# Moving layer two's memory products and one convolution chunk between engines in a two-layer hybrid decoder

**Trace summary.** The page is one execution under the profiler, slowest core; times in us unless marked ns, Lnnn a source line. Parts: engine busy times, 40 slices in busy tenths (PEclk is TensorE's granted clock), DMA queues, the critical chain, the costliest instruction groups (busy, mean ns, idle before and its releaser), DMA issues.

```text
span 1663.1 us, 21922 instructions
## 1 busy us (share of the span) xinstructions
PE 1564.7 (94%) x7654; PEld 1318.9 (79%) x7654; DVE 1298.5 (78%) x1531; ACT 1072.4 (64%) x1376; POOL 54.4 (3%) x91
## 2 busy tenths in 40 slices
PE   7999999997996698799999999999999999999996
PEld 7898888886975586688888788888888888887884
DVE  5855444454799555598999999999899999899996
ACT  5645444443453554477777777777778778777774
POOL 1100000000000000003000000000000000000100
PEclk9999999998998899799999999999999999999998
DMA  9535445553621334597999999999999999999992
GB/s 372 196 133 190 177 177 202 180 199 111 224 84 57 108 127 181 197 370 290 365 375 372 367 373 374 387 378 360 373 377 376 374 373 376 374 378 364 412 392 89
DMA packets 66731, 465.02 MB, mean 280 GB/s; under 512 B 7392, under 2 KB 7536, under 8 KB 12528
## 3 DMA queue, kind: packets, MB, share of 16 engines
q1 hardware_dynamic: 62160, 447.98, 70.4%
q0 software_dynamic: 4240, 15.21, 2.4%
q10 hardware_dynamic: 272, 1.05, 0.2%
HBM read 458.44 MB, written 5.78 MB: 279 GB/s over the span
## 4 chain that ended last, share of the span: by engine, by line
PE 57%; issue 35%; DVE 5%; POOL 1%; ACT 1%; DMA 0%; POOLq 0%; DVEq 0%; ACTq 0%
PE ps L310 54%; DVE buf_b L1061 2%; PE ps L1443 1%; DVE w_lo L294 1%; PE ps L1275 1%; POOL stat L401 0%; PE ps L1549 0%; PE ps L1509 0%; POOL row L371 0%; ACT w_hi L287 0%; DVE buf_c L972 0%; DMA buf_c<-x_rows,slot_row 0%; POOL stat L398 0%; DVE buf_b L934 0%; PE ps L1541 0%
## 5 line engine op out<-in xcount | busy, mean ns | idle before, releaser
L294 DVE TENSOR_TENSOR w_lo<-raw,w_hi 128x1024 fp32r<-128x1024 f32 x838 | 982.5, 1220 | 210.6 <-ACT w_hi L287 209.9
L287 ACT ACTIVATE w_hi<-raw 128x1024 fp32r<-128x1024 f32 x838 | 842.7, 1056 | 343.7 <-PE ps L310 336.1
L310 PE MATMUL ps<-w_hi,xt_hi 128*128 128x512 f32 x1584 | 627.2, 396 | 7.5 <-DVE xt_lo L1093 5.9
L310 PE MATMUL ps<-w_lo,xt_hi 128*128 128x512 f32 x1584 | 619.6, 391 | 0.0
L310 PE MATMUL ps<-w_hi,xt_lo 128*128 128x512 f32 x1584 | 618.2, 390 | 0.0
L310 PEld LDWEIGHTS ps<-w_hi,xt_hi 128*128 128x128 f32 x1584 | 298.5, 188 | 70.0 <-issue 10.7
L310 PEld LDWEIGHTS ps<-w_lo,xt_hi 128*128 128x128 f32 x1584 | 298.3, 188 | 63.8
L310 PEld LDWEIGHTS ps<-w_hi,xt_lo 128*128 128x128 f32 x1584 | 298.8, 189 | 60.1
L310 PE MATMUL ps<-w_hi,hn_hi 128*128 128x512 f32 (+1 forms) x272 | 104.5, 384 | 3.1 <-DVE hn_lo L840 1.7
L310 PE MATMUL ps<-w_lo,hn_hi 128*128 128x512 f32 (+1 forms) x272 | 104.2, 383 | 0.0
L310 PE MATMUL ps<-w_hi,hn_lo 128*128 128x512 f32 (+1 forms) x272 | 104.1, 383 | 0.0
(11 more groups left out here) (224 smaller groups left out, 953.4 us busy)
## 6 DMA issues: line engine op xcount, KB each, us to landing
raw<-stream SPq DMA_DIRECT2D x419, 1024.0 KB, 6.8
row<-rows POOLq DMA_DIRECT2D x10, 512.0 KB, 4.8
y_rows<-buf_b POOLq DMA_DIRECT2D x7, 512.0 KB, 9.0
buf_b<-mem SPq DMA_DIRECT2D x1, 1024.0 KB, 5.1
res<-x SPq DMA_DIRECT2D x1, 1024.0 KB, 17.0
buf_c<-mem SPq DMA_DIRECT2D x1, 1024.0 KB, 5.1
buf_a<-stream SPq DMA_DIRECT2D x1, 1024.0 KB, 6.8
buf_v<-stream SPq DMA_DIRECT2D x1, 1024.0 KB, 9.0
```

What stands on the lines that cost most here:

```text
L287: nc.scalar.activation(w_hi[:, r % SPLIT, o], source(u, early)[:, o], ACT.Copy).then_inc(s_hi, 1)
L294: ins = nc.vector.tensor_tensor(w_lo[:, r % SPLIT, o], source(u, early)[:, o], w_hi[:, r % SPLIT, o].bitcast(F32), ALU.subtract)
L310: mm = nc.tensor.matmul(out_ap, lhs, rhs, start=start and i == 0, stop=stop and i == 2)
```

**Old kernel.**

- time, median of 3 (range): 1667.35 us (1666.97 to 1667.87)
- profiled execution: its own time / span: 1664.96 us / 1663.1 us
- busy: TensorE / VectorE / ScalarE: 94% / 78% / 64% of the span
- granted TensorE clock over the span: 0.975

**Computes.**

```python
def conv_module(h, ...):
    a = h @ pw1_w + pw1_b                       # 1024 -> 2048
    u = a[..., :D] * jax.nn.sigmoid(a[..., D:])
    v = depthwise_causal_conv(u, dw_w, 31 taps) + dw_b
    v = jax.nn.silu(layer_norm(v, ln_g, ln_b))  # over the 1024 channels
    return v @ pw2_w + pw2_b
def mem_cross_attention(h, mem_n, wq, wkv, wo):
    q = h @ wq
    kv = mem_n @ wkv                            # keys, then values; needs only mem
    ...                                         # 4 heads, softmax
    return o @ wo
for i in range(2):
    x = x + rms_norm(mixer(rms_norm(x)))        # layer 1: pooling, layer 2: conv_module
    x = x + rms_norm(mem_cross_attention(rms_norm(x), mem_n, ...))
    x = x + rms_norm(ffn(rms_norm(x)))          # layer 1: dense SwiGLU, layer 2: top-2 of 8 experts
```

**Patch.** The unit `k1d` goes ahead of `pw1` in the stream, and its product behind the last down product of the dense block; the memory tokens are loaded again and turned (`mem_again`) ahead of the last two down products. The value units are cut in two pairs: one half of `v1a` is multiplied between the sums for the mean and the sums of squares, the other between those and `pw2`; `v1b` is multiplied after `pw2`. TensorE makes three of the convolution chunks (5, 6, 7), VectorE five, in one pair and one group of three, four taps in place of three per `pw1` unit. The means start with TensorE's chunks.

```diff
--- before.py
+++ after.py
@@ -42,15 +42,15 @@
 EPS = 1e-6
 NB = S // P
 NC = D // P
-PE_CHUNKS = (6, 7)
+PE_CHUNKS = (5, 6, 7)
 DIAGS = 16
-GROUPS = ((0, 1), (2, 3), (4, 5))
+GROUPS = ((0, 1), (2, 3, 4))
 UNIT = 2048
 HALF = UNIT // 2
 RING = 6
 STASH = 4
 SPLIT = 3
-TAPS_PW1, TAPS_KV = 3, 6
+TAPS_PW1 = 4
 NT = 512
 STEPS = F // NT
 PER_STEP = 6
@@ -71,8 +71,8 @@
 _at = 0
 U = {}
 for _name, _n in (("k0", 4), ("v0a", 2), ("pool", 1), ("v0b", 2), ("q0", 4), ("k1a", 1), ("o0", 4), ("k1b", 1), ("ffn", 4),
-                  ("k1c", 1), ("ffn_rest", PER_FFN - 4), ("pw1", 8), ("k1d", 1),
-                  ("v1", 4), ("pw2", 4), ("q1", 4), ("o1", 4), ("moe", E * PER_FFN)):
+                  ("k1c", 1), ("ffn_rest", PER_FFN - 4), ("k1d", 1), ("pw1", 8), ("v1a", 2), ("pw2", 4), ("v1b", 2),
+                  ("q1", 4), ("o1", 4), ("moe", E * PER_FFN)):
     U[_name] = _at
     _at += _n
 UNITS = _at
@@ -93,9 +93,9 @@
 
 STAT = {n: i for i, n in enumerate(("mem", "mix0", "post_mix0", "xa0", "post_xa0", "ffn0", "post_ffn0", "mix1",
                                     "post_mix1", "xa1", "post_xa1", "ffn1", "post_ffn1"))}
-TURN = {n: i for i, n in enumerate(("mem", "mix0", "xa0", "ffn0", "mix1", "mem_again", "xa1", "ffn1"))}
+TURN = {n: i for i, n in enumerate(("mem", "mix0", "xa0", "ffn0", "mem_again", "mix1", "xa1", "ffn1"))}
 XN = {n: i for i, n in enumerate(("mem", "mix0", "mix1"))}
-XT = {n: i for i, n in enumerate(("mem", "pooled", "xa0", "o0", "ffn0", "mix1", "mem_again", "z", "xa1", "o1", "ffn1",
+XT = {n: i for i, n in enumerate(("mem", "pooled", "xa0", "o0", "ffn0", "mem_again", "mix1", "z", "xa1", "o1", "ffn1",
                                   "gather"))}
 RES = {n: i for i, n in enumerate(("mix0", "xa0", "ffn0", "mix1", "xa1"))}
 POST = {n: i for i, n in enumerate(("post_mix0", "post_xa0", "post_ffn0", "post_mix1", "post_xa1", "post_ffn1"))}
@@ -233,6 +233,10 @@
 
             return (pool_b, pool_c)[c // 2 % 2][:, c, PAD:PAD + S]
 
+        def conv_bank(n):
+
+            return ps[:, (6, 7, 5)[n], 0:S]
+
         def gain(name, c):
             return col[:, COL[name] + c:COL[name] + c + 1]
 
@@ -325,9 +329,9 @@
                 if n == SPLIT:
                     sp.dma_start(res[:, :, :], x[0].rearrange("(b p) d -> p b d", p=P)).then_inc(s_in, 16)
                 load(sp, unit(n), n)
-                if n == U["pw1"] + RING - 1:
-                    sp.wait_ge(s_turn, NC * (TURN["mix1"] + 1))
-                    sp.dma_start(tok_c, mem[0].rearrange("(b p) d -> p b d", p=P)).then_inc(s_mem2, 16)
+                if n == U["k1d"] - RING:
+                    sp.wait_ge(s_sq, NB * (STAT["ffn0"] + 1))
+                    sp.dma_start(tok_b, mem[0].rearrange("(b p) d -> p b d", p=P)).then_inc(s_mem2, 16)
 
             def sp_units(i0, i1, p=0):
 
@@ -547,13 +551,6 @@
                     act.wait_ge(s_used, n0 + c // 2 + 1)
                     nc.scalar.copy(dst[:, c, :], ps[:, 4 + c % 4, 0:S]).then_inc(s_mine, 1)
 
-            def values_out(n0):
-                for n in range(2):
-                    ahead(n0 + 2 * n + 1 + SPLIT)
-                    act.wait_ge(s_used, n0 + 2 * n + 2)
-                    for b in range(NB):
-                        nc.scalar.copy(buf_v[:, b, n * NT:n * NT + NT], y_ps[:, b, n, :]).then_inc(s_vc, 1)
-
             def half_values_out(name, n, bank0):
 
                 act.wait_ge(s_used, U[name] + 2)
@@ -569,8 +566,8 @@
             def attention(layer):
                 n0 = U[f"q{layer}"]
                 high = (hnh, xth)[layer]
-                ahead(n0 + (1, SPLIT)[layer])
-                chunks_out(f"xa{layer}", f"xa{layer}", (0, 4)[layer], high)
+                ahead(n0 + 1)
+                chunks_out(f"xa{layer}", f"xa{layer}", 0, high)
                 ahead(n0 + SPLIT)
                 statistics(f"xa{layer}", res, tok_b, f"mix{layer}")
                 chan_result(chan_a, s_qc, n0)
@@ -694,15 +691,29 @@
                 for d in range(2):
                     f = unit(U["ffn_rest"] + 6 * d)
                     step(2 * i + (1 + d), (1 + d) % 2, (f[0] + 2 * i, f[1]), False, True)
-            at[0] = U["pw1"]
-            ahead(U["pw1"] - 1 + SPLIT)
-            act.wait_ge(s_used, U["pw1"])
+            at[0] = U["k1d"]
+            ahead(U["k1d"] + 1)
+            chunks_out("mem_again", "mem", 4, hnh)
+            ahead(U["k1d"] + 2)
+            act.wait_ge(s_used, U["k1d"])
             statistics("post_ffn0", y_tok, tok_b, banks=True)
+            ahead(U["k1d"] + SPLIT)
+            key_pair_out("k1d", 6, 4)
             ahead(U["pw1"] + SPLIT)
 
 
             statistics("mix1", res, tok_b, "ffn0")
             chunks_out("mix1", "mix1")
+
+            def diagonals(i0, i1):
+
+                for i in range(i0, i1):
+                    if i >= DIAGS:
+                        act.wait_ge(s_dused, i - DIAGS + 1)
+                    nc.scalar.activation(diags[:, i % DIAGS, :], ident[:, :], ACT.Copy, scale=gain("dw_w", i % TAPS * NC + PE_CHUNKS[i // TAPS])
+                                         ).then_inc(s_diag, 1)
+
+            diagonals(0, DIAGS)
             for c in range(NC):
                 ahead(U["pw1"] + c + 1 + SPLIT)
                 act.wait_ge(s_used, U["pw1"] + c + 1)
@@ -710,29 +721,14 @@
                     act.wait_ge(s_u, c - 1)
                 nc.scalar.activation(sg_glu[:, c % 2, :], ps[:, 5 + 2 * (c % 2), 0:S], ACT.Sigmoid,
                                      bias=gain("pw1_b", NC + c)).then_inc(s_sg, 1)
-            chunks_out("mem_again", "mem", 0)
-
-            def diagonals(i0, i1):
-
-                for i in range(i0, i1):
-                    if i >= DIAGS:
-                        act.wait_ge(s_dused, i - DIAGS + 1)
-                    nc.scalar.activation(diags[:, i % DIAGS, :], ident[:, :], ACT.Copy, scale=gain("dw_w", i % TAPS * NC + PE_CHUNKS[i // TAPS])
-                                         ).then_inc(s_diag, 1)
-
-            diagonals(0, DIAGS)
-            ahead(U["k1d"] + 1 + SPLIT)
-            key_pair_out("k1d", 6, 4)
-            act.wait_ge(s_u, NC)
-            values_out(U["v1"])
-            ahead(U["pw2"] + SPLIT)
-            diagonals(DIAGS, TAPS * len(PE_CHUNKS))
             for n, c in enumerate(PE_CHUNKS):
+                diagonals(max(DIAGS, TAPS * n + DIAGS), min(TAPS * len(PE_CHUNKS), TAPS * (n + 1) + DIAGS))
                 act.wait_ge(s_dused, TAPS * (n + 1))
-                nc.scalar.activation(chan_b[:, c, :], ps[:, 6 + n, 0:S], ACT.Identity, bias=gain("dw_b", c)).then_inc(s_cb, 1)
+                nc.scalar.activation(chan_b[:, c, :], conv_bank(n), ACT.Identity, bias=gain("dw_b", c)).then_inc(s_cb, 1)
             for c in range(NC):
                 act.wait_ge(s_xc, c + 1)
                 nc.scalar.activation(chan_c[:, c, :], chan_b[:, c, :], ACT.Square).then_inc(s_vq, 1)
+            ahead(U["pw2"] + 2)
             act.wait_ge(s_ln, 2)
             nc.scalar.activation(ln_row[:, 1, :], ps[:, 5, 0:S], ACT.Sqrt, scale=1.0 / D, bias=eps[:, 0:1]).then_inc(s_vs, 1)
             for c in range(NC):
@@ -741,9 +737,12 @@
                                      ).then_inc(s_z, 1)
                 nc.scalar.activation(xth[:, c, :], chan_b[:, c, :], ACT.Silu, scale=gain("ln_g", c), bias=gain("ln_b", c)
                                      ).then_inc(s_xth, 1)
+            act.wait_ge(s_u, NC)
+            half_values_out("v1a", 0, 6)
             ahead(U["pw2"] + 3 + SPLIT)
             statistics("post_mix1", tok_a, tok_c, made=(s_p2, 1))
-            ahead(U["pw2"] + 4 + SPLIT)
+            ahead(U["v1b"] + SPLIT)
+            half_values_out("v1b", 1, 6)
             attention(1)
 
 
@@ -861,8 +860,8 @@
             def attention(layer):
                 n0 = U[f"q{layer}"]
                 high, low = ((hnh, hnl), (xth, xtl))[layer]
-                ahead(n0 + (1, SPLIT)[layer])
-                chunks_rest(f"xa{layer}", f"xa{layer}", (0, 4)[layer], high, low)
+                ahead(n0 + 1)
+                chunks_rest(f"xa{layer}", f"xa{layer}", 0, high, low)
                 ahead(n0 + SPLIT)
                 root_inverse(f"xa{layer}")
 
@@ -1023,9 +1022,11 @@
                 for d in range(2):
                     f = unit(U["ffn_rest"] + 6 * d)
                     step(2 * i + (1 + d), (1 + d) % 2, (f[0] + 2 * i, f[1]), False, True)
-            at[0] = U["pw1"]
-            ahead(U["pw1"] - 1 + SPLIT)
-            dve.wait_ge(s_used, U["pw1"])
+            at[0] = U["k1d"]
+            ahead(U["k1d"] + 1)
+            chunks_rest("mem_again", "mem", 4, hnh, hnl)
+            ahead(U["k1d"] + 2)
+            dve.wait_ge(s_used, U["k1d"])
             add_to_residual("post_ffn0", y_tok, 5, tok_c)
 
 
@@ -1069,12 +1070,7 @@
                 gated_unit(c)
                 if c >= 2:
                     taps(TAPS_PW1)
-            chunks_rest("mem_again", "mem", 0)
-            for n in range(U["k1d"] + SPLIT, U["pw2"]):
-                taps(TAPS_KV)
```

(49 more changed lines are left out.)

**Effect.** Change in run time: -1.3%.

| | before | after |
|---|---|---|
| time, median of 4 (range), us | 1667.16 (1664.77 to 1667.87) | 1644.13 (1642.43 to 1645.18) |
| profiled execution: own time / span, us | 1664.96 / 1663.1 | 1643.12 / 1641.3 |
| busy TensorE / VectorE / ScalarE | 94% / 78% / 64% | 96% / 78% / 66% |
| granted TensorE clock | 0.975 | 0.985 |

The ratio is 0.9866, with a 95% interval of 0.985 to 0.9882: 23.0 us less by the medians, 21.8 us by the two profiled spans (the profiled run of before was one of its quicker ones).

What follows compares the result with a forecast made beforehand. VectorE was taken to bound the kernel where the change acts, from the last gated chunk to the mean. Terms: -30 + 1 - 2 + 3 + 3.7 + 3 + 1, about -20 us, giving 1647.5 us, between 1639 and 1657.

Steps and rivals of the forecast that it cites:

- VectorE's stretch from the last gated convolution chunk to the mean of the layer norm: From the last gated chunk to the mean: VectorE never rests and sets the end; about 30 us gone.
- the forecast of 17, 12 and 3: Last gated chunk to mean: taps 46 us instead of 62.7; 11.6 us of splits and about 3 of memory turning leave.
- TensorE's 93 diagonal products: In the convolution, beside VectorE's taps: they need 40 us and still fit under 46.
- The key unit behind the dense block: At the dense block's end: turning memory adds 3.7 us, ScalarE reaches mix1's statistics about 3 us later.
- The key product itself: At the dense block's end: about 5.9 us, fitting the 8.7 us wait.
- The denser `pw1` stage: In the pw1 stage: costs 1 us.
- that term: At the dense block's end: ScalarE reaches mix1's statistics about 3 us later, after the key copy and one more split.
- Layer norm: Value half of 5.9 us holds up the squares, which take about 3.5 us instead of 6.6; loses about 1 us.
- The second half: Between the squares' end and pw2: the second value half just fills the 5.9 us there.
- `pw2` was to regain 2 us: In pw2: with TensorE's clock warm, it regains 2 us.
- the last value pair: Behind pw2: 11.8 us of v1b replace a wait of at most 7.1 us, engine warm after; 3 us net lost.
- The way to slower: In the longer convolution: TensorE's clock drops, 93 products take 81 us instead of 46, kernel ends near 1682 us; slower 0.04.

**Why the prediction was right.**

The prediction said 1647.5 us, 20 us less; it came to 1644.13, 23.0 us less (21.8 by the profiled spans).

**Main cause: VectorE's stretch from the last gated convolution chunk to the mean of the layer norm.** It fell from 78.0 to 47.3 us, by 30.7; the prediction had 30. VectorE hardly rested there before: 152 tap operations took 60.6 us, the splits of weight units 12.8, the low part of the memory tokens 3.2, and it waited 1.5 us for ScalarE (the prediction had no wait at all). After the change 112 taps are left, 44.5 us, and half a unit's split, 1.2 us. So the taps gave about 16 us, the splits 12 and the memory tokens 3, close to the forecast of 17, 12 and 3. One run confirms that the taps carry their part: with the units moved but TensorE making only two chunks, the kernel took 1657.53 us, 13.4 more than after, and the stretch 13.0 us more, for 31 tap operations of 0.40 us (12.3 us) put back.

**TensorE's side of that stretch was sized too small, and nearly ended it.** The prediction set 40 us for TensorE's 93 diagonal products under 46 us of taps, a margin of 6 us. The measured margin was 0.6 us. TensorE had waited 4.5 us for the last gated chunk, and behind that wait the products ran at a granted clock of 0.50 for their first 4.2 us and then at 1.00, 42.5 us in all; and ten sums for the mean, 2.3 us, which the prediction left out, followed them before VectorE's last tap ended. In the run with the third chunk alone, where nothing held them up, the same 93 products took 40.2 us at 1.00. That VectorE still ended the stretch was in part luck.

**The gain of the parts is not the sum of their gains.** The moved units alone brought 9.1 us (1666.63 to 1657.53), the third chunk alone 3.2 (to 1663.45, with 1.8 to 5.2 in its interval), both together 23.0 in their own series (1667.16 to 1644.13). Alone, the third chunk waits on TensorE for the value products, so the diagonal products start at 493.3 us, end at 533.4, and VectorE waits 10.7 us for the mean, which comes only 0.7 us earlier than before. Moving the value and key units frees TensorE just when the third chunk needs it.

**The key unit behind the dense block.** The prediction priced this at 6.7 us lost there: 3.7 for turning the memory tokens, 3 for ScalarE reaching the next statistics later. Measured: 3.7 up to the mean of the dense block's output, 3.3 more to the turn of `mix1`, 0.8 regained as that turn ran at a granted clock of 0.75 instead of 0.61, 6.2 in all. The 0.8 is not sure to come with the change: in the run with two chunks on TensorE, which has the same order there, that turn ran at 0.55 and regained nothing. The key product itself fitted the wait, as forecast: TensorE still waited 6.3 us behind it. The denser `pw1` stage was to cost 1 us and cost 0.5. With the statistics put ahead of the key copy and split, the turn came 3.2 us sooner and the kernel took 1639.84 us, 4.3 less by the medians and 2.0 by the spans, so that term was the order on ScalarE. The move still pays: with the key unit and the turn of the memory put back behind `pw1`, `pw1` started 6.8 us earlier but the kernel took 1650.79 us, 6.7 more, as TensorE then ended the stretch.

**The value products in the waits.** Layer norm was to lose 1 us and lost 1.1. The first value half, 5.49 us, stands ahead of the squares' sums, but keeps TensorE busy: those 16 instructions took 3.47 us at a granted clock of 1.00, against 6.60 at 0.56 behind an idle TensorE before. The second half stands where TensorE waited for root, scaling and Silu. `pw2` was to regain 2 us from the clock and regained 1.7 (23.73 to 22.06 us, granted clock 0.92 to 1.00). Behind `pw2` the last value pair was to cost 3 us net: the turn for the attention starts 3.7 us later after the end of `pw2`, takes 1.91 instead of 3.66 us, and by the end of the attention 2.6 us are lost.

The clock readings:

```profile
538.90:545.60 6.70, 6.58 (x16) 4.99 (x16) 1.89 (x6) 3.66 (x9) 0.00 (x0) 0.56 0.56 213
551.40:575.20 23.80, 23.71 (x96) 19.16 (x96) 9.63 (x12) 10.92 (x16) 0.00 (x0) 0.92 0.30 95
```

are windows of the kernel before over the squares' sums and `pw2` (window, length, busy us and instructions of TensorE, its weight loads, VectorE, ScalarE and GpSimd, granted clock as a share of full speed, DMA share, GB/s), and these are the same two of after:

```profile
519.10:522.60 3.50, 3.50 (x18) 3.08 (x17) 2.28 (x2) 3.29 (x3) 0.00 (x0) 1.00 0.01 2
528.50:550.60 22.10, 22.09 (x97) 18.29 (x98) 11.89 (x15) 13.64 (x20) 0.00 (x0) 1.00 0.40 155
```

The Trainium skill, "TensorE: Matmul & The Clock Gate", section "What's actually happening", knows two states of the engine, 1.2 GHz when it has idled and 2.4 GHz when it has been busy. The trace agrees: the same 16 instructions at 6.60 and 3.47 us, a factor of 1.9.

**The way to slower**, a clock that drops in the longer convolution and takes the kernel to 1682 us, came only for the first 4.2 us of the products, at 0.50; over the whole stretch the granted clock was 0.95.

What is not separated: how much of the 9.1 us of the moved units comes from the value units and how much from the key unit when two chunks are on TensorE; neither was moved alone in that setting. Nor is the order of splits and mean: before, VectorE split three more units between its last tap and the mean, and read the sums 3.0 us after TensorE had them ready. Reading the mean ahead of those splits, with nothing else moved, was not run; by that trace it could bring the mean forward by at most those 3.0 us.

**What to carry to other kernels.**

When one engine bounds a stretch, count all that may end it, with the sums that follow and the clock that it will find, before adding up savings: here a chunk handed to TensorE was worth about 3 us while TensorE still had other work there, and 13.4 once that work had gone, and then TensorE was 0.6 us from ending the stretch itself. Products that depend on nothing recent belong in the waits of a dependent chain; here they cost about their own length less the wait, and gave part of it back by keeping TensorE's clock up (3.47 us instead of 6.60 for the sums behind them). After such a move, look at the in-order neighbours: a copy and a split put ahead of a statistic delayed the next turn by 3 us, and a change of order took that back.

**What the runs showed of the hardware.**

The cost of a tap was the same whether two or three independent chunks were interleaved: a round of two takes 0.79 us and a round of three 1.19, 0.396 us a tap, though one operation is recorded at 0.476. The chain of after shows VectorE's taps (L1062) at the step from pairs to triples:

```profile
473.76 0.54 DVE buf_b L1062 x2
474.29 0.26 issue
...
478.29 0.93 DVE buf_b L1062 x3
479.22 0.26 issue
```

So the 0.26 us called "issue" in the rounds of two is no idle slot that a third operation could have filled. The Trainium skill, "VectorE: DVE Perf Modes", section "The DRAIN you can't avoid", says that a semaphore after each operation adds nothing to a row of operations. Every tap here waits for a semaphore in both groupings, so no run of this case shows what leaving them out would do.
